# Attention's score and maxima products on 128 rows instead of 96 and 105

**Profiler page.** The page is one execution under the profiler, slowest core; times in us unless marked ns, Lnnn a source line. Parts: engine busy times, 40 slices in busy tenths (PEclk is TensorE's granted clock), DMA queues, the critical chain, the costliest instruction groups (busy, mean ns, idle before and its releaser), DMA issues.

```text
span 605.3 us, 12633 instructions; the slowest of 8 cores (593.1 to 605.3 us)
## 1 busy us (share of the span) xinstructions
PE 547.1 (90%) x3877; PEld 514.1 (85%) x3877; DVE 399.2 (66%) x763; ACT 337.0 (56%) x674; POOL 279.0 (46%) x226
## 2 busy tenths in 40 slices
PE   3998869899999999999989779999999999999980
PEld 3997769897778888888979669999999999999970
DVE  3499989767657667475118797878787788532315
ACT  4556666755487676666314683566656666543312
POOL 0220330011044545355337789676666666765713
PEclk9999998999999999897589879999999999999995
DMA  7775626500000000043024324555555546554102
GB/s 204 214 212 162 103 67 193 181 2 0 2 2 1 2 2 2 1 168 134 14 69 141 105 74 146 200 180 165 180 175 173 160 151 232 193 192 144 55 1 76
DMA packets 24052, 67.72 MB, mean 112 GB/s; under 512 B 6706, under 2 KB 9099, under 8 KB 23851
## 3 DMA queue, kind: packets, MB, share of 16 engines
q1 hardware_dynamic: 23668, 66.63, 35.5%
q10 hardware_dynamic: 320, 0.30, 0.2%
HBM read 65.30 MB, written 1.61 MB: 111 GB/s over the span
## 4 chain that ended last, share of the span: by engine, by line
PE 73%; DVE 10%; issue 7%; ACT 5%; DMA 3%; POOL 2%; DVEq 0%; SPq 0%; ACTq 0%; POOLq 0%
PE at_s L89 5%; PE at_m L89 5%; PE at_s L91 5%; PE at_s L90 5%; PE at_m L91 4%; PE at_m L90 4%; PE at_k L89 4%; PE at_k L90 4%; PE at_k L91 4%; PE at_o L89 3%; PE at_o L90 3%; PE at_o L91 3%; PE tk_b L89 3%; PE tk_b L91 3%; PE tk_b L90 2%
## 5 line engine op out<-in xcount | busy, mean ns | idle before, releaser
L1493 POOL TENSOR_TENSOR ff_w_lo<-ff_raw,ff_w_hi 128x1024 fp32r<-128x1024 f32 (+1 forms) x50 | 132.6, 2657 | 37.5 <-ACT ff_w_hi L1572 37.4
L1572 ACT ACTIVATE ff_w_hi<-ff_raw 128x1024 fp32r<-128x1024 f32 (+1 forms) x78 | 87.1, 1118 | 24.0 <-PE at_m L91 9.8
L1004 POOL TENSOR_TENSOR at_p_lo<-at_p,at_p_hi 128x264 fp32r<-128x264 f32 x64 | 58.1, 912 | 83.8 <-ACT at_p_hi L1058 80.5
L89 PE MATMUL tk_b<-keys_keys,tk_ring_hi 128*128 128x288 f32 (+2 forms) x184 | 57.8, 314 | 16.3 <-DVE tk_ring_lo L517 11.0
L91 PE MATMUL tk_b<-keys_keys,tk_ring_hi 128*128 128x288 f32 (+2 forms) x184 | 56.3, 306 | 0.0
L90 PE MATMUL tk_b<-keys_keys,tk_ring_lo 128*128 128x288 f32 (+2 forms) x184 | 56.3, 306 | 0.0
L89 PEld LDWEIGHTS tk_b<-keys_keys,tk_ring_hi 128*128 128x128 f32 x184 | 35.7, 194 | 18.7 <-issue 18.4
L1093 DVE TENSOR_REDUCE at_nm<-at_m 100x1 f32<-100x512 f32 (+1 forms) x64 | 42.5, 687 | 11.2 <-PE at_m L1192 10.2
L89 PE MATMUL at_s<-ff_x_hi,ff_w_hi 128*128 128x280 f32 x136 | 41.2, 303 | 5.8 <-POOL ff_x_lo L1550 5.8
L1672 DVE TENSOR_TENSOR ff_w_lo<-ff_raw,ff_w_hi 128x1024 fp32r<-128x1024 f32 (+1 forms) x28 | 41.8, 1494 | 1.6 <-ACT ff_w_hi L1572 1.6
L517 DVE TENSOR_TENSOR tk_ring_lo<-tk_raw,tk_ring_hi 128x1024 fp32r<-128x1024 f32 (+1 forms) x29 | 34.9, 1213 | 11.1 <-ACT tk_ring_hi L361 11.0
(11 more groups left out here) (410 smaller groups left out, 1909.1 us busy)
## 6 DMA issues: line engine op xcount, KB each, us to landing
ff_raw<-in_w_up SPq DMA_DIRECT2D x44, 512.0 KB, 3.7
ff_raw<-in_w_down SPq DMA_DIRECT2D x16, 704.0 KB, 5.1
tk_raw<-in_x_all SPq DMA_DIRECT2D x16, 512.0 KB, 4.8
ff_raw<-in_w_o SPq DMA_DIRECT2D x8, 512.0 KB, 5.4
ff_raw<-in_w_pg SPq DMA_DIRECT2D x8, 512.0 KB, 3.5
tk_raw<-in_w_qu SPq DMA_DIRECT2D x6, 512.0 KB, 6.2
ff_res<-in_x_res SPq DMA_DIRECT2D x1, 1120.0 KB, 5.1
out_y<-ff_r SPq DMA_DIRECT2D x8, 140.0 KB, 1.8
```

What stands on the lines that cost most here:

```text
L89: pe.matmul(out, lh, rh, start=first, stop=False, skip_group_check=True)
L1004: pool.tensor_tensor(p_lo[:, i % H_RING, 0:w], p[:, i % P_RING, 0:w], f32(p_hi[:, i % H_RING, 0:w]), ALU.subtract).then_inc(low, 1)
L1493: pool.tensor_tensor(w_lo[n % RAWS_F][:, 0:width(n)], raw[n % RAWS_F][:, 0:width(n)], f32(w_hi[n % RAWS_F][:, 0:width(n)]), ALU.subtract). ...
L1572: act.activation(w_hi[n % RAWS_F][:, 0:width(n)], raw[n % RAWS_F][:, 0:width(n)], ACT.Copy).then_inc(whi, 1)
```

**Old kernel.**

- time, median of 3 runs: 605.02 us
- the profiled execution: its time: 606.84 us
- its span on the slowest core (6): 605.3 us, mean granted clock 0.944
- the other cores: core 1 603.7 us (0.944), core 4 597.8 (0.955), core 5 597.6 (0.962), core 0 596.7 (0.962), core 3 594.8 (0.964), core 7 593.4 (0.963), core 2 593.1 (0.965)
- busy on core 6: TensorE 547.1 us (90%), VectorE 399.2 (66%), ScalarE 337.0 (56%), GpSimd 279.0 (46%)
- the chain that ended last: TensorE 73%, VectorE 10%, issue 7%, ScalarE 5%
- mean of one weight load, 180 to 260 us: 96 rows by 128 columns 192 ns (scores), 128 by 128 201 ns (keys)

**Task.**

```python
k = jnp.concatenate([kv[..., :QK_NOPE],                                     # 64 rows of a key
                     jnp.broadcast_to(kr[:, :, None, :], (B, T, N_HEADS, QK_ROPE))], axis=-1)   # 32 rows
qf = jnp.concatenate([q_nope, q_rope], axis=-1)
...
s = jnp.einsum('bqhd,bkhd->bhqk', qi, k).astype(jnp.float32) * ATTN_SCALE   # contraction over 96
mask = k_chunk[None, :] <= qc[:, None]
s = jnp.where(mask[None, None], s, NEG)
p = jax.nn.softmax(s, axis=-1).astype(v.dtype)
return jnp.einsum('bhqk,bkhd->bqhd', p, v)
```

**Patch.** The rows 105 to 127 (96 to 127 in the low parts) of queries and keys are filled with zeros, and the score and maxima products take all 128 rows. GpSimd clears the queries' rows at the start, the mask tile's ahead of its load and the low keys' after the mask is copied; the copies of the rotary rows for the other two key slots go down to row 127. The three score matmuls become one call of `product`, which issues the same three, in the same order.

```diff
--- before.py
+++ after.py
@@ -293,7 +293,7 @@
                     for t in range(TRIGS):
                         sp.dma_start(trig_k[:, t, :], g["trig_k"][t]).then_inc(trig_in[t], 16)
                 if name == "T4":
-                    sp.wait_ge(n_done, 1)
+                    sp.wait_ge(zeroed, 3)
                     sp.dma_start(mask[QK:ROWS, :], g["k_mask"]).then_inc(mask_in, 16)
                 if name in TRIG_BESIDE:
                     t = TRIG_BESIDE[name]
@@ -317,16 +317,16 @@
 
                 pool.wait_ge(low_p, lows[0])
                 pool.wait_ge(q_high, h + 1)
-                pool.tensor_tensor(keep.q_lo[:, h, :], q[:, h % Q_RING, 0:PQ], f32(keep.q_hi[0:QK, h, :]), ALU.subtract).then_inc(q_low, 1)
+                pool.tensor_tensor(keep.q_lo[0:QK, h, :], q[:, h % Q_RING, 0:PQ], f32(keep.q_hi[0:QK, h, :]), ALU.subtract).then_inc(q_low, 1)
 
             pool.memset(u[:, :, GROUPS, :], 0.0).then_inc(cleared, 1)
+            pool.wait_ge(cleared, 1)
+            pool.memset(f32(keep.q_both[QK:P]), 0.0).then_inc(selected, 1)
             pool.wait_ge(const_in, 8 * 16)
-            pool.wait_ge(cleared, 1)
             for h in range(HEADS):
-                if h:
-                    pool.wait_ge(selected, h)
+                pool.wait_ge(selected, h + 1)
                 pool.tensor_copy(keep.q_hi[QK:ROWS, h, :], sel[QK:ROWS, :]).then_inc(selected, 1)
-            pool.wait_ge(selected, HEADS)
+            pool.wait_ge(selected, HEADS + 1)
             lows = [0]
             for i, name in enumerate(STEPS):
                 for n in SPLIT[i]:
@@ -339,6 +339,8 @@
                     for t in q_wide:
                         pool.memset(f32(t), 0.0).then_inc(zeroed, 1)
                     pool.wait_ge(zeroed, 2)
+                    pool.memset(mask[QK:P, :], 0.0).then_inc(zeroed, 1)
+                    pool.wait_ge(zeroed, 3)
                 if name == "new":
                     pool.wait_ge(qn_high, 1)
                     pool.tensor_tensor(qn_lo, work[:, :, 0:NT], f32(qn_hi), ALU.subtract).then_inc(qn_low, 1)
@@ -349,8 +351,10 @@
                 if name == "T9":
                     pool.wait_ge(mask_in, 16)
                     pool.wait_ge(q_low, HEADS)
-                    pool.tensor_copy(keep.k_hi[0][QK:ROWS, :], mask[QK:ROWS, :]).then_inc(masked, 1)
+                    pool.tensor_copy(keep.k_hi[0][QK:P, :], mask[QK:P, :]).then_inc(masked, 1)
                     pool.wait_ge(masked, 1)
+                    pool.memset(f32(keep.k_lo[0][QK:P, :]), 0.0).then_inc(masked, 1)
+                    pool.wait_ge(masked, 2)
 
         def on_act(act):
             def split(n):
@@ -988,7 +992,7 @@
             wait_stored(pool)
             pool.wait_ge(first.c_low, TILES)
             pool.wait_ge(first.low_p, len(BY_POOL))
-            pool.tensor_copy(keep.k_lo[1][NOPE:QK, :], f32(keep.k_lo[0][NOPE:QK, :])).then_inc(ropes_p, 1)
+            pool.tensor_copy(keep.k_lo[1][NOPE:P, :], f32(keep.k_lo[0][NOPE:P, :])).then_inc(ropes_p, 1)
             pool.wait_ge(row_hi, 1)
             pool.wait_ge(ropes_p, 1)
             pool.tensor_tensor(mixh_lo[:, :, PQ:NT], keep.o_s[:, :, :], f32(mixh_hi[:, :, PQ:NT]), ALU.subtract).then_inc(row_lo, 1)
@@ -1032,7 +1036,7 @@
                 elif kind == "peaks" and n == (0, 0):
                     act.wait_ge(first.c_high, TILES)
                     act.wait_ge(first.masked, 1)
-                    act.activation(keep.k_hi[1][NOPE:ROWS, :], f32(keep.k_hi[0][NOPE:ROWS, :]), ACT.Copy).then_inc(ropes_a, 1)
+                    act.activation(keep.k_hi[1][NOPE:P, :], f32(keep.k_hi[0][NOPE:P, :]), ACT.Copy).then_inc(ropes_a, 1)
                 elif kind == "v":
                     act.wait_ge(v_done, n + 1)
                     act.activation(keep.v_hi[:, n, :, 0:VD], by_head(ps_v[n % 2]), ACT.Copy).then_inc(v_high, 1)
@@ -1060,7 +1064,7 @@
                 if cols is not None:
 
                     act.wait_ge(v_done, TILES)
-                    act.activation(keep.k_hi[2][NOPE:ROWS, cols], f32(keep.k_hi[0][NOPE:ROWS, cols]), ACT.Copy).then_inc(ropes_a, 1)
+                    act.activation(keep.k_hi[2][NOPE:P, cols], f32(keep.k_hi[0][NOPE:P, cols]), ACT.Copy).then_inc(ropes_a, 1)
                 h = finished(i, SPREAD_AFTER)
                 if h is not None:
                     act.wait_ge(spread, h + 1)
@@ -1137,7 +1141,8 @@
                 cols = third_slot(i)[1]
                 if cols is not None:
                     dve.wait_ge(v_done, TILES)
-                    dve.tensor_copy(keep.k_lo[2][NOPE:QK, cols], f32(keep.k_lo[0][NOPE:QK, cols])).then_inc(ropes_d, 1)
+                    dve.wait_ge(first.masked, 2)
+                    dve.tensor_copy(keep.k_lo[2][NOPE:P, cols], f32(keep.k_lo[0][NOPE:P, cols])).then_inc(ropes_d, 1)
                 h = finished(i, SCALE_AFTER)
                 if h is not None:
                     dve.wait_ge(inverted, h + 1)
@@ -1183,14 +1188,14 @@
                 total, (q0, width, _) = h * NPEAK + n, CUTS[cut]
                 pe.wait_ge(key_hi, 2 * (h // 2 * GROUPS + c) + 2)
                 if h == 0:
-                    pe.wait_ge(first.masked, 1)
-                    pe.wait_ge(first.selected, HEADS)
+                    pe.wait_ge(first.masked, 2)
+                    pe.wait_ge(first.selected, HEADS + 1)
                 if slot(h):
                     pe.wait_ge(ropes_a, 1 if slot(h) == 1 else 1 + GROUPS)
                 if total >= M_RING:
                     pe.wait_ge(reduced, total - M_RING + 1)
-                pe.matmul(ps_m[total % M_RING][0:width, :], keep.q_hi[0:ROWS, h, q0:q0 + width],
-                          keep.k_hi[slot(h)][0:ROWS, c * CW:(c + 1) * CW], start=True, stop=True, skip_group_check=True)\
+                pe.matmul(ps_m[total % M_RING][0:width, :], keep.q_hi[:, h, q0:q0 + width],
+                          keep.k_hi[slot(h)][:, c * CW:(c + 1) * CW], start=True, stop=True, skip_group_check=True)\
                   .then_inc(peaked, 1)
 
             def turn(h):
@@ -1218,9 +1223,7 @@
                 for kt, at, q0 in places(kts)[0]:
                     out, cols = ps_s[i % 2][:, at:at + PQ - q0], slice(kt * P, (kt + 1) * P)
                     k_hi, k_lo = keep.k_hi[slot(h)], keep.k_lo[slot(h)]
-                    pe.matmul(out, k_hi[0:ROWS, cols], keep.q_hi[0:ROWS, h, q0:PQ], start=True, stop=False, skip_group_check=True)
-                    pe.matmul(out, k_lo[0:QK, cols], keep.q_hi[0:QK, h, q0:PQ], start=False, stop=False, skip_group_check=True)
-                    mm = pe.matmul(out, k_hi[0:QK, cols], keep.q_lo[0:QK, h, q0:PQ], start=False, stop=True, skip_group_check=True)
+                    mm = product(pe, out, (k_hi[:, cols], k_lo[:, cols]), (keep.q_hi[:, h, q0:PQ], keep.q_lo[:, h, q0:PQ]), True, True)
                 mm.then_inc(scored, 1)
 
             def values(i):
@@ -1897,8 +1900,8 @@
         base = nc.sbuf_base
         with ExitStack() as inner:
             br = Arena(nc, inner, "keys")
-            keep.q_hi, keep.q_lo = br.pair("q", [P, HEADS, PQ])
-            keep.q_lo = keep.q_lo[0:QK]
+            keep.q_both = br.sb("q_both", [P, 2, HEADS, PQ], F32R)
+            keep.q_hi, keep.q_lo = keep.q_both[:, 0], keep.q_both[:, 1]
             keep.wk_hi, keep.wk_lo = br.pair("wk", [P, 4, 2 * P])
 
 
```

**Predicted.** TensorE was taken to bound attention, with the granted clock on slow cores able to move the end. Added clearing and copies 0 us, clock gain 6.7 us: 605.0 - 6.7 = 598.3, predicted 598 us, range 593 to 606.5.

**Effect.** Faster: a run takes 1.0% less time than it did.

The kernel takes 599.5 us (median of 4 runs, 599.02 to 600.2) against 605.04 before: a ratio of 0.9898 with a 95% interval of 0.9875 to 0.9922, 5.5 us less. Timed once more, in a later set of runs, the same change gave 0.9896 (0.9862 to 0.9931). Left out of every ratio, median and count here are executions in which the cores of one die (four of the eight) ran at a disturbed, lower clock, and four cores so disturbed in one profiled execution.

A forecast was written before the change was run, and what follows sets the result against it.

The forecast's parts named there:

- No product becomes longer or shorter by its height: In attention's back-to-back products on TensorE: weight loads last as long with 96 rows as with 128 (192 and 201 ns).
- The clearing, the later mask load and the longer copies cost nothing: GpSimd clearings of some 2 us each and a mask load held about 1 us lie off the critical path: 0 us.
- The clock heeds the rows, idle or not: In attention's last two heads, score products raised to 128 rows may bring the clock back early; over 0.5% faster: 0.50.
- The gain is 6.7 us, one slow core's stretch less that of a good one: From the inverse's product to the output projection: core 6's 23.3 us less core 3's 16.6 us, gained on slow cores.
- The further microsecond that a shorter dip was to bring: The one short clock dip left after the slow cores' gain may shrink by a us more; not in the 598.3 sum.
- The strongest way to the other side: Clock ignores zero rows, value products keep 66 columns, some core stays low: 605 us, or 607; within 0.5%: 0.38.

**Why the prediction was right.**

**The main cause.** The kernel became 5.5 us faster (605.0 to 599.5 us) because TensorE's granted clock comes back early in the last two heads of attention on every core, and it comes back because the score and maxima products take more rows. Before the change, 46 of 208 core spans were over 602 us. In the profiled execution the two such cores were those whose clock stayed at its lower level (1.2 GHz) from the start of the last two heads to the output projection, and each took 23.3 us for that stretch, where the other six took 16.1 to 18.2 us. After the change the eight cores took 15.4 to 16.8 us for the same products (the slowest core 16.6), and none of 64 core spans was over 602 us. As the time is that of the slowest of eight cores, taking this tail away is worth more than the 2.5 us by which the median core gained. That the rows do it, and not something beside them, is shown by two runs: with every zero written and the products on 105 and 96 rows the kernel was as slow as before (1.002, 0.998 to 1.006), and with 120 rows, none of them full, it was 0.8% faster (0.992, 0.989 to 0.995).

**Point by point.**

- *No product becomes longer or shorter by its height.* Held: at the full clock a load took 190 ns with 96 rows and 191 with 128, a product of 264 columns 284 and 283 ns. The 192 and 201 ns on which this step rested came from a stretch (180 to 260 us) whose last part was not at the full clock (0.91), so they were no clean comparison; between 180 and 200 us, at 1.00, the key products' loads took 188 to 189 ns before the change. The step holds for these heights only; with 64 rows in turn with 128, three products of 132 columns took 0.62 instead of 0.34 us.
- *The clearing, the later mask load and the longer copies cost nothing.* Held: alone they gave a ratio of 1.002, not to be told from 1. GpSimd's four clearing and copying steps took 3.6 (the one at the start, for which no time had been given), 1.8, 1.9 and 1.8 us. The copy took 2.0 us before the change too.
- *The clock heeds the rows, idle or not.* This was the doubtful step, with an even chance, and it held: rows of zeros carry the clock. The trace before only showed that cores with the same work differed and that the projection's full products brought the clock back; it could not tell rows from columns. The forecast called the rows the only difference between score products and the projection's, but score products also stream 66 to 264 columns of data against 280. The experiments, which changed the rows alone, could tell.
- *The gain is 6.7 us, one slow core's stretch less that of a good one.* The stretch itself shrank by just that (23.3 to 16.6 us), and the profiled execution by 6.6 us (606.84 to 600.2), but the median time fell by 5.5 us. The term was mis-sized because it was read in one execution, itself 1.8 us above the median before, and because the time is a maximum: once the slow cores are cured, another core is the slowest. In 26 executions of the kernel before, the slowest core was 0 to 9.3 us behind the slowest of those under 602 us, with a median of 5.4 us, which is close to what was gained. The further microsecond that a shorter dip was to bring was not had on the slowest core after, 16.6 us being what the good core needed before; the fastest core after took 291.19 - 275.75 = 15.4 us.
- *The strongest way to the other side, that zeros are not heeded and the time stays at 605 us.* It did not come about; it is what happened where the two low score products were raised by one row only, to 97, and the rest left on 105 (1.001, 14 of 56 core spans over 602 us).

The timeline of TensorE on that fastest core (core 6 after) has the 15.4 us, and that of core 7 after the longest stretch, 293.76 - 276.98 = 16.8 us:

```profile
275.75 0.62 PE L1250 MATMUL at_k<-at_inverses,at_ones 1*64 1x264 f32 x2 [1.15 <-ACT keys_q_both L1031]
...
291.19 0.37 PE L89 MATMUL at_m<-keep_mixp_hi,ff_w_hi 128*128 128x280 f32 x1
...
276.98 1.11 PE L1250 MATMUL at_k<-at_inverses,at_ones 1*64 1x264 f32 x2 [1.16 <-ACT keys_q_both L1031]
...
293.76 0.38 PE L89 MATMUL at_m<-keep_mixp_hi,ff_w_hi 128*128 128x280 f32 x1
```

A second gain, not priced here, lies ahead of that stretch: between 140 and 260 us, 10 of 48 windows of 20 us (six on each core) had a granted clock under 1.00 before, 2 after. It was not forecast, and it goes with the rows as the first one does: 9 of 48 with the zeros written and the products on 105 and 96 rows, and 5 of 24 on 105 and 97, the two runs without gain; 2 of 48 with only the high score product and the maxima on 128 rows, 2 with all on 120, and 1 when the whole change was timed again.

The Trainium skill, page "TensorE: Matmul & The Clock Gate", section "What's actually happening", describes a gate between two levels, 1.2 and 2.4 GHz, set by how busy the array has been of late. The two levels agree with the windows here (0.50 and 1.00). That being busy is enough to bring the upper level back does not: before the change TensorE was busy for all of 280 to 285 us, and for some 20 us more, at 0.50.

**What stays open.** Where only the high score product and the maxima went to 128 rows and the two low score products stayed on 96, most of the gain was there (0.993, 0.989 to 0.996; 320 rows over the three score products of a tile, against 297 before). These two were raised together, so it isn't known which of them counts more; in the last head there are no maxima, which speaks for the score product but was only argued. How the rows enter, whether one by one or in steps finer than 32, isn't settled either: groups of 32 are refuted (97 rows in each low product brought nothing, 128 + 96 + 96 brought most), and the ratios with 320, 360 and 384 rows over the three products (0.9926, 0.9920, 0.9896) lie in order but their intervals overlap.

**What to carry to other kernels.**

Where TensorE is fully busy and yet at the lower clock in a profile, look at how many rows its products take, not only at its idle gaps: rows filled with zeros cost no time on TensorE here and brought the clock back. Look at every core's span and clock, not only the slowest core's page, since on 8 cores the rare bad stretch of one core sets the time; and price such a cure as the gap between the slowest core and what would be slowest without it, over several executions (median 5.4 us here, 5.5 us gained), not as the bad stretch of one.

**What the hardware showed that was not expected.**

- The clock depended on the rows of the operands even when they were zeros. With 105, 97 and 97 rows in the three score products and 105 in the maxima, 14 of 56 core spans were over 602 us; with 128, 96 and 96, and 128 in the maxima, none of 56.
- Score products of 64 rows in turn with one of 128 are slower, not faster: 0.62 us for three products of 132 columns against 0.34 us for 105, 96 and 96 rows, both at a granted clock of 1.00. Two score products on 64 rows instead of 96 made the kernel 14% slower than before the change (ratio 1.140), the clock's fall included, though the third had 128 rows instead of 105.
